# The rests of eighteen weight chunks move from VectorE to GpSimd in the first attention of a two-layer decoder

### Which function is being tuned?

```python
def dilated_mixer(h, w_qkv, w_o, cos, sin):
    B, S, _ = h.shape
    qkv = (h @ w_qkv).reshape(B, S, len(A_GROUPS), 3, A_HEADS, HEAD_DIM)
    for g, (window, dil) in enumerate(A_GROUPS):
        q = apply_partial_rope(qkv[:, :, g, 0], cos, sin)
        k = apply_partial_rope(qkv[:, :, g, 1], cos, sin)
        o, lse = dilated_window_attention(q, k, qkv[:, :, g, 2], window, dil)
        ...
    alpha = jax.nn.softmax(jnp.stack(lses, axis=0), axis=0)
    mixed = jnp.sum(alpha[..., None] * o, axis=0)
    return mixed.reshape(B, S, A_HEADS * HEAD_DIM).astype(h.dtype) @ w_o
...
for l in range(DEPTH):
    shift, scale, gate = ada_mod(c_act, mod_mix_w[l], mod_mix_b[l], 3)   # c_act @ w + b
    h = rms_norm(x, norm_pre_mix[l]) * (1.0 + scale) + shift
    y = dilated_mixer(...) if l == 0 else diff_mixer(...)
    x = x + gate * rms_norm(y, norm_post_mix[l])
    ...  # gated ConvFFN, modulated in the same way
```

### What was edited?

In the three turns with projections, VectorE only counts the six chunks past, and GpSimd computes their rests, with the same subtraction on the same tiles, between its fetches of the modulation halves. One wait for the last of these rests comes before VectorE's first own rest in the fourth turn, since the rests are counted in order.

```diff
 # VectorE, attend_pair, turns with projections: the same edit at six places
                     rope_chunk(0)
                     mod_halves(2 if pair == 1 else 1)
-                    rest_of_chunk()
+                    at.passed("chunk")
                     maxima(1)
...
                     pair_columns(*PAIR_COLUMNS[pair])
-                    rest_of_chunk()
+                    at.passed("chunk")
                     if pair != 1:
                         mod_halves(1)
 # VectorE, the fourth turn
                     normalise(2, 1)
+                    dve.wait_ge(*at.done(lo_ready, 2))
                     rest_of_chunk()
 # GpSimd
-            for pair in range(4 * PAIRS):
-                for half in range(2):
+            def split_rest():
+                slot = at.at("chunk", 3)
+                pool.wait_ge(*at.done(hi_ready))
+                pool.wait_ge(*at.done(lo_ready, -1))
+                pool.tensor_tensor(wlo[:, slot, :], raw[:, slot, :], whi[:, slot, :].bitcast(F32), ALU.subtract).then_inc(*at.here(lo_ready))
+                at.passed("chunk")
+            fetched = [0]
+            def fetch_halves(n):
+                for _ in range(n):
+                    pair, half = divmod(fetched[0], 2)
                     if pair < 12:
                         fetch_mod(mod_ffn_w[0], pair * 2 * P, half)
                     else:
                         fetch_mod(mod_mix_w[0], 2 * D + (pair - 12) * 2 * P, half)
+                    fetched[0] += 1
+            fetch_halves(2 + sum(V_HALVES))
+            at.passed("chunk", 3 * DT // 2 + 9)
+            for pair in range(PAIRS - 1):
+                fetch_halves(2 if pair == 1 else 1)
+                split_rest()
+                fetch_halves(1)
+                split_rest()
+                fetch_halves(1)
+                split_rest()
+                fetch_halves(2)
+                for _ in range(3):
+                    split_rest()
+                if pair != 1:
+                    fetch_halves(1)
```

### What does the profiler show before the change?

How to read it: one execution, slowest core, us unless ns; L and a number is a source line. 1 busy time by engine, 2 the same in 40 slices (tenths; PEclk the granted TensorE clock), 3 DMA queues, 4 the chain that set the end, 5 groups by cost and what they waited for, 6 DMA issues and landing times.

```text
span 1405.8 us, 17895 instructions
## 1 busy us (share of the span) xinstructions
PE 1354.0 (96%) x6932; PEld 1107.7 (79%) x6936; DVE 916.0 (65%) x1616; ACT 582.3 (41%) x994; POOL 152.7 (11%) x240
## 2 busy tenths in 40 slices
PE   4999999999999999999999999998999999999998
PEld 3779788888788788887887787776888778887886
DVE  7777889886678777763556648997577444443223
ACT  3543344445543334332215537777543333332212
POOL 2001101000411111110113001221210000000000
PEclk9999999999999999999999999999999999999999
DMA  9436434331156555553652232112145333333231
GB/s 331 146 101 209 146 99 151 103 109 46 54 170 196 169 177 180 181 168 100 209 186 69 75 90 60 47 61 91 30 141 161 100 89 95 90 93 102 90 100 65
DMA packets 168665, 171.47 MB, mean 122 GB/s; under 512 B 5269, under 2 KB 140806, under 8 KB 168582
## 3 DMA queue, kind: packets, MB, share of 16 engines
q1 hardware_dynamic: 154224, 119.59, 27.9%
q0 software_dynamic: 13824, 50.34, 10.6%
q10 hardware_dynamic: 534, 0.41, 0.1%
HBM read 168.22 MB, written 2.10 MB: 121 GB/s over the span
## 4 chain that ended last, share of the span: by engine, by line
PE 81%; DVE 8%; ACT 5%; issue 2%; POOL 2%; DMA 1%; SPq 0%; POOLq 0%; ACTq 0%; DVEq 0%
PE ps L657 20%; PE ps L585 15%; PE ps L586 15%; PE ps L587 15%; PE ps L1111 2%; PE ps L818 2%; PE ps L908 2%; ACT prob L1763 2%; PE ps L896 2%; PE ps L628 1%; PE ps L639 1%; PE ps L1240 1%; DVE prob L2496 1%; POOL osum L2685 1%; DVE wlo L1873 1%
## 5 line engine op out<-in xcount | busy, mean ns | idle before, releaser
L585 PE MATMUL ps<-hhi,whi 128*128 128x512 f32 (+1 forms) x1008 | 396.0, 393 | 2.7 <-DVE hlo L1964 2.1
L1873 DVE TENSOR_TENSOR wlo<-raw,whi 128x1024 fp32r<-128x1024 f32 x198 | 241.6, 1221 | 233.2 <-ACT whi L1343 233.2
L587 PE MATMUL ps<-hhi,wlo 128*128 128x512 f32 (+1 forms) x1008 | 387.2, 384 | 0.0
L586 PE MATMUL ps<-hlo,whi 128*128 128x512 f32 (+1 forms) x1008 | 387.2, 384 | 0.0
L1343 ACT ACTIVATE whi<-raw 128x1024 fp32r<-128x1024 f32 x200 | 209.8, 1051 | 244.8 <-PE ps L657 169.5
L585 PEld LDWEIGHTS ps<-hhi,whi 128*128 128x128 f32 x1008 | 189.6, 188 | 45.2 <-DVE hlo L1964 2.9
L587 PEld LDWEIGHTS ps<-hhi,wlo 128*128 128x128 f32 x1008 | 189.4, 188 | 41.4
L586 PEld LDWEIGHTS ps<-hlo,whi 128*128 128x128 f32 x1008 | 189.6, 188 | 39.1 <-issue 1.0
L2071 DVE SCALAR_TENSOR_TENSOR macc<-mraw,csil,macc 128x256 f32<-128x256 f32 x294 | 142.3, 484 | 13.7 <-DMA mraw<-in_mod_ffn_w_dram 4.4
L657 PE MATMUL ps<-whi,ghi 128*128 128x512 f32 x352 | 109.6, 393 | 1.7 <-DVE tmp L2435 1.7
L657 PE MATMUL ps<-wlo,ghi 128*128 128x512 f32 x352 | 109.6, 393 | 0.0
(11 more groups left out here) (307 smaller groups left out, 1969.4 us busy)
## 6 DMA issues: line engine op xcount, KB each, us to landing
mraw<-in_mod_ffn_w_dram POOLq DMA_DIRECT2D x48, 512.0 KB, 3.9
raw<-in_ffn_w_gate_dram SPq DMA_DIRECT2D x44, 512.0 KB, 3.8
raw<-in_ffn_w_up_dram SPq DMA_DIRECT2D x44, 512.0 KB, 3.7
raw<-in_ffn_w_down_dram SPq DMA_DIRECT2D x44, 512.0 KB, 3.5
mraw<-in_mod_mix_w_dram POOLq DMA_DIRECT2D x32, 512.0 KB, 4.7
raw<-in_a_w_qkv_dram SPq DMA_DIRECT2D x28, 512.0 KB, 4.7
mstart<-in_mod_mix_w_dram SPq DMA_DIRECT2D x8, 1024.0 KB, 14.7
mraw<-in_kv_mod_w_dram POOLq DMA_DIRECT2D x16, 512.0 KB, 3.9
```

The costliest lines, as they stand in the source:

```text
L585: pe.matmul(out_, whi[:, slot, cols], rhs_hi, start=first, stop=False)
L586: pe.matmul(out_, whi[:, slot, cols], rhs_lo, start=False, stop=False)
L587: return pe.matmul(out_, wlo[:, slot, cols], rhs_hi, start=False, stop=last)
L1873: dve.tensor_tensor(wlo[:, slot, :], raw[:, slot, :], head, ALU.subtract).then_inc(*at.here(lo_ready, ahead))
```

### How fast was the old version?

| What | Value |
|---|---|
| Time, median of 3 | 1406.59 us (1405.31 to 1407.58) |
| The profiled execution | 1407.62 us, span of its instructions 1405.8 us |
| Busy: TensorE matmul | 1354.0 us, 96% |
| Busy: VectorE | 916.0 us, 65% |
| Busy: ScalarE | 582.3 us, 41% |
| Busy: GpSimd | 152.7 us, 11% |
| Mean granted TensorE clock | 0.991 of full speed |
| Rests on VectorE (line 1873) | 198, 241.6 us busy, mean 1221 ns |

### What was expected?

TensorE was taken to bound the turns where the rests move; only the seam before the fourth turn would gain, 1.1 + 3.4 = 4.5 us, 1406.6 - 4.5 = 1402.1 us. Predicted 1402.3 us, range 1400.0 to 1407.3.

### Faster or slower?

Change in run time: +0.54%.

| | Before | After |
|---|---|---|
| Time, median of 4 | 1405.95 us (1405.31 to 1407.58) | 1412.66 us (1411.16 to 1415.18) |
| Ratio | 1 | 1.0054, 95% interval 1.0039 to 1.0069 |
| Span of the profiled execution | 1405.8 us | 1410.8 us |

The changed kernel is slower by 6.7 us by the medians. In both kernels the first maxima of a turn can be found in the timeline, and they mark off the stage. The first three lengths are the turns with projections, each from its first maxima to those of the next turn; the last is the fourth turn up to its last maxima.

What follows compares the result with a forecast made beforehand.

Steps and rivals of the forecast that it cites:

- TensorE bounds the three turns, and sparing VectorE there buys nothing by itself: Turns where the rests move: TensorE busy 34.00 of 34.00 us, so most of VectorE's spared 18 x 1.13 us buys nothing.
- A rest that comes one or two microseconds later keeps no matmul waiting: Turns with moved rests: heads are made two chunks ahead of use, so rests a microsecond or two later delay no matmul.
- At the seam before the fourth turn a wait of TensorE of 1.82 us shrinks to about 0.7 us, the clock then stays up, and 4.5 us come back: Before the fourth turn: maxima start 1.13 us earlier; 1.1 us of wait plus 3.4 us of clock loss return, 4.5 us.
- A GpSimd subtraction costs VectorE nothing: Turns with moved rests: the sum spared VectorE 1.13 us per rest and charged GpSimd 2.39 us, with no slowing of VectorE.
- the strongest way to a slower kernel: Turns with moved rests: subtractions slow VectorE 0.15 us on each of 18 rests, about 1409 us; slower by over 0.2%: 0.08.

### Why was the prediction wrong?

The prediction was 1402.3 us, faster by 4.3 us; the change made the kernel slower by 6.7 us, because GpSimd's 18 subtractions held VectorE for 28.9 us while sparing it only 19.0 us. The rests moved in three turns of the first attention; the fourth turn has no projections, and the passage from the third to the fourth is called the seam. The forecast's steps, one by one:

- **TensorE bounds the three turns, and sparing VectorE there buys nothing by itself.** Right: with the GpSimd subtractions cut to one column, so that VectorE is spared and not disturbed, the three turns take 164.55 us against 165.68 us before, and the 1.1 us lie in the third of them, at the seam.
- **A rest that comes one or two microseconds later keeps no matmul waiting.** Right: TensorE waits for no rest in the changed kernel's turns.
- **At the seam before the fourth turn a wait of TensorE of 1.82 us shrinks to about 0.7 us, the clock then stays up, and 4.5 us come back.** Right where VectorE is not disturbed, but it did not happen in the changed kernel. With one column on GpSimd the wait is 0.6 us, the granted clock is 1.00 through the fourth turn, where it was 0.86 before, and turns and fourth turn together are 4.2 us shorter (1.1 and 3.05 us, where the forecast had 1.1 and 3.4); the whole kernel is 2.9 us faster by the medians (ratio 0.9983, interval 0.9971 to 0.9996). That the clock stays up because the wait is shorter is not shown: with the GpSimd subtractions in quarters TensorE waited 1.69 us just ahead of the seam and 0.64 us behind it, and the granted clock stayed at 1.00 there too. In the changed kernel GpSimd's last rest of the turn stretched VectorE's rotation of the queries from 0.69 to 1.77 us just ahead of the seam, TensorE waited 2.04 us there, and the clock fell to half speed for some 3 us.
- **A GpSimd subtraction costs VectorE nothing.** This is the step that failed, and the main cause of the outcome. The sum took the 1.13 us of each rest off VectorE and charged only GpSimd's time for it. That the subtractions slow VectorE was named as the strongest way to a slower kernel, but at 0.15 us each, about a tenth of what it is, with a time of about 1409 us; a slower kernel was given a chance of 0.08. Measured, VectorE was held for 28.9 us by 18 subtractions, 1.6 us each: the same instructions were busy for 161.42 us beside the full subtractions and for 132.49 us beside subtractions of one column. The relief was 19.0 us, so VectorE ended about 10 us worse off in turns where it had 14 us to spare over 165.5 us, and not at the places where it was needed. Over the turns TensorE stood 8.8 us in place of 1.0, all of it in waits for VectorE's normalised weights and queries, and the turns grew by 8.3 us.

That the holding alone does this was shown from the other side too: 18 subtractions on GpSimd whose result nobody reads, added to the kernel before, kept VectorE busy for 27.5 us more and made the kernel 19.7 us slower (1425.02 us, ratio 1.0146).

The prediction went by a row that showed how long the subtraction takes on GpSimd (2.39 us). Only two such subtractions were in the kernel before, at 369 and 760 us, and the VectorE instructions beside them read PSUM (one of them, a product of 1024 columns, took its usual 1.22 us), so the cost could not be seen there. The Trainium skill states it, in "SBUF — State Buffer", section "Who interferes with whom": a VectorE instruction with two SBUF inputs contends with a GpSimd instruction that reads SBUF, and one in a two-port mode with GpSimd, and the later of the two is fully blocked. The trace agrees: the stretched instructions are products and subtractions of two SBUF tiles (0.69 to 2.91 us) and TENSOR_SCALAR from SBUF to SBUF (0.62 to 3.09 us; no row shows in which mode it ran), and the maxima and shuffles that read PSUM stay at 0.95 and 0.74 us. In one point the order by the profile is the other way round: three TENSOR_SCALAR that were held to the end of a subtraction had started 0.25 us ahead of it, but behind the start of GpSimd's fetch (0.77 us), which ran into the subtraction.

### What carries over to other kernels?

Moving elementwise work from VectorE to GpSimd isn't free for VectorE when both work in SBUF: count, for each moved instruction, the time that GpSimd takes for it and look which VectorE instructions will stand beside it, those on SBUF alone or those that read PSUM. Before such a move, cut the moved work to one column on the new engine and time that: it tells what the relief can bring when nothing is held, here 2.9 us. Smaller pieces on GpSimd give back part of it, since VectorE gets in between some of them: in quarters the kernel was level with the kernel before.

### What did the runs show of the hardware that was not expected?

- A VectorE instruction of 0.62 to 0.69 us on SBUF tiles alone that met a GpSimd subtraction of 128x1024 (2.4 us) was not slowed in proportion but ended 0.4 to 0.6 us behind it; a TENSOR_SCALAR of 0.62 us took up to 3.09 us.
- GpSimd is held too, but little: at two places its subtraction and a VectorE instruction of 0.68 us on two SBUF tiles started within 0.15 us of each other, VectorE's took its usual time, and the subtraction took 2.77 and 2.94 us in place of 2.40.
- Four subtractions of 256 columns in a row let a VectorE instruction with two SBUF tiles in between (mostly 1.10 to 1.23 in place of 0.69 us), and held a TENSOR_SCALAR of 0.62 us to the end of the row where it had started just ahead of the first of them (3.49 us), but not in the middle of a row (0.90 us).
- After a wait of TensorE of 0.6 us at the seam its granted clock stayed at full speed (1.00); after waits of 1.82 us (kernel before) and 2.04 us (changed kernel) it fell to half (0.50), that is from the 2.4 to the 1.2 GHz level, for some 3 to 7 us. The length of the one wait does not decide this: the clock stayed at 1.00 after 1.76 us in the middle of the changed kernel's second turn, after 1.69 us ahead of the seam with the subtractions in quarters, and after 2.05 us in the first turn with the unneeded subtractions added. What decides it the runs do not show.
